# Causal masks of the short query blocks by TensorE, with the diagonal tiles first in each head

## The diff under test

For the blocks s = 0, 1, 2 the diagonal tile's score product is split in two, its first 128 columns apart from the others, and a second product accumulates into those 128 columns: the identity times `lowb`, which is -1e9 where the key lies behind the query and 0 elsewhere. The multiplication of PT by the triangle is gone for these blocks; the five longer blocks keep it on GpSimd. For s > 0 a head now begins with its diagonal tiles, in turn with three full tiles in the scores (d, k, d, k, d, k, then the other full tiles); the value products take each such pair the other way round (k, d). The value product's start and stop flags follow the new first and last tile. The rounds of the buffer placement start their search at seeds 15, 30 and so on, where it was 0.

```diff
--- before.py
+++ after.py
@@ -307,8 +307,8 @@
         return op
 
 
-    def place(self, times=None):
-        for seed in range(200):
+    def place(self, times=None, first=0):
+        for seed in range(first, first + 200):
             plan = self._place(seed, times)
             if isinstance(plan, list):
                 return plan
@@ -560,6 +560,7 @@
 GAPCAP = 40
 GAPTIME = 5.0
 ROUNDS = 4
+SEED = 15
 
 
 def bcast(v, dims):
@@ -623,6 +624,7 @@
     identb = S.buf("identb", 128, BF16, pin=True)
     trib = S.buf("trib", 128, BF16, pin=True)
     onesb = S.buf("onesb", 2, BF16, pin=True)
+    lowb = S.buf("lowb", 128, BF16, pin=True)
     mhalf = S.buf("mhalf", 4, pin=True)
     half = S.buf("half", 4, pin=True)
     zero1 = S.buf("zero1", 1, pin=True)
@@ -730,6 +732,7 @@
         load_ada(ch)
     cp("dve", identb.v, identf.v, [identf], [identb])
     cp("dve", trib.v, trif.v, [trif], [trib])
+    ts("dve", lowb.v, trif.v, -1.0, ALU.add, 1e9, ALU.mult, [trif], [lowb])
     ms("dve", onesb.v, 1.0, [onesb])
     ms("dve", mhalf.v, -0.5, [mhalf])
     ms("dve", half.v, 0.5, [half])
@@ -1433,12 +1436,23 @@
         ffn_load(loads[si])
         ym = rg["ym"]()
         q0 = s * 512
-        items = []
+        items, later, first_last = [], [], {}
         for h in range(8):
-            items += [(h, kb, ((0, kb, 0),)) for kb in range(4 * s)]
-            items.append((h, 4 * s, ((0, 4 * s, 0),)))
-            items.append((h, 4 * s + 1, ((0, 4 * s + 1, 128),)))
-            items.append((h, 4 * s + 2, ((0, 4 * s + 2, 256), (256, 4 * s + 3, 384))))
+            ks = [(h, kb, ((0, kb, 0),)) for kb in range(4 * s)]
+            ds = [(h, 4 * s, ((0, 4 * s, 0),)), (h, 4 * s + 1, ((0, 4 * s + 1, 128),)),
+                  (h, 4 * s + 2, ((0, 4 * s + 2, 256), (256, 4 * s + 3, 384)))]
+            n = len(items)
+            if s:
+                for d, k in zip(ds, ks):
+                    items += [d, k]
+                    later += [k, d]
+                items += ks[3:]
+                later += ks[3:]
+            else:
+                items += ds
+                later += ds
+            ends = later[n], later[-1]
+            first_last[h] = ends
         nL, nF = len(items), len(fill)
         done = 0
 
@@ -1449,26 +1463,31 @@
             t = k0 // 4
             cols = 0
             for o, kb, c0 in parts:
-                mm([(PS[bk][:, o:o + 512 - c0], KT[t][h // 4].v[0:96, h % 4 * 512 + (kb % 4) * 128:h % 4 * 512 + (kb % 4 + 1) * 128],
-                     Qcur.v[0:96, h * 512 + c0:(h + 1) * 512], True, True, {})],
-                   [(KT[t][h // 4], h), (KT[t][h // 4], "pe"), (Qcur, (h, 0)), (Qcur, (h, 1))], [PSB[bk]])
+                kt, q = KT[t][h // 4].v[0:96, h % 4 * 512 + (kb % 4) * 128:h % 4 * 512 + (kb % 4 + 1) * 128], Qcur.v[0:96, h * 512 + c0:(h + 1) * 512]
+                lst = [(PS[bk][:, o:o + 512 - c0], kt, q, True, True, {})]
+                if kb >= 4 * s and s < 3:
+                    lst = [(PS[bk][:, o + 128:o + 512 - c0], kt, q[:, 128:], True, True, {})] if c0 < 384 else []
+                    lst += [(PS[bk][:, o:o + 128], kt, q[:, 0:128], True, False, {}), (PS[bk][:, o:o + 128], identb.v, lowb.v, False, True, {})]
+                mm(lst,
+                   [(KT[t][h // 4], h), (KT[t][h // 4], "pe"), (Qcur, (h, 0)), (Qcur, (h, 1)), identb, lowb], [PSB[bk]])
                 cols = o + 512 - c0
             return it, bk, PT(), cols
 
         def emit_E(x):
             (h, k0, parts), bk, pt, cols = x
             act(pt.v[:, 0:cols], PS[bk][:, 0:cols], AF.Exp, [PSB[bk]], [pt], scale=SCALE)
-            if k0 >= 4 * s:
+            if k0 >= 4 * s >= 12:
                 n = len(parts)
                 v = bcast(pt.v, [[256, n], [1, 128]])
-                tt("dve" if s < 3 else "pool", v, v, bcast(trib.v, [[0, n], [1, 128]]), ALU.mult, [pt, trib], [pt])
+                tt("pool", v, v, bcast(trib.v, [[0, n], [1, 128]]), ALU.mult, [pt, trib], [pt])
 
         def emit_PV(x, ab):
             (h, k0, parts), bk, pt, cols = x
             t = k0 // 4
             for o, kb, c0 in parts:
                 vo = (kb % 4) * 768 + (h // 2) * 192 + (h % 2) * 64
-                mm([(PS[ab][:, c0:512], Vt[t].v[:, vo:vo + 128], pt.v[:, o:o + 512 - c0], kb == 0, kb == 4 * s + 3, {})], [Vt[t], pt], [PSB[ab]])
+                mm([(PS[ab][:, c0:512], Vt[t].v[:, vo:vo + 128], pt.v[:, o:o + 512 - c0], x[0] is first_last[h][0] and o == 0,
+                     x[0] is first_last[h][1] and (o, kb) == parts[-1][:2], {})], [Vt[t], pt], [PSB[ab]])
 
         pair_t = {}
 
@@ -1492,19 +1511,19 @@
                 tt("pool", ym.v[:, p * 512:(p + 1) * 512], Y.v, N.v, ALU.mult, [Y, N], [(ym, p)])
 
         heads_acc = {}
-        ahead = []
+        ahead = {}
         for i in range(nL + LOOK):
             if i < nL:
                 x = emit_S(items[i])
-                ahead.append(x)
+                ahead[items[i]] = x
             if i >= LOOK:
-                y = ahead.pop(0)
+                y = ahead.pop(later[i - LOOK])
                 h = y[0][0]
                 if h not in heads_acc:
                     heads_acc[h] = 3 + accb[0] % 2
                     accb[0] += 1
                 emit_PV(y, heads_acc[h])
-                if y[0][1] == 4 * s + 2:
+                if y[0] is first_last[h][1]:
                     head_end(h, heads_acc[h])
             if i < nL:
                 emit_E(x)
@@ -1609,14 +1628,14 @@
         S0 = Sched()
         record(nc, S0, dr, arena, psum)
         plan, best = S0.place(), None
-        for _ in range(ROUNDS):
+        for k in range(ROUNDS):
             S = Sched(plan)
             S.views = True
             record(nc, S, dr, arena, psum)
             S.schedule()
             if best is None or S.model_time < best[0]:
                 best = (S.model_time, plan)
-            plan = S0.place(S.times()) or best[1]
+            plan = S0.place(S.times(), SEED * (k + 1)) or best[1]
         S = Sched(best[1])
         record(nc, S, dr, arena, psum)
         with nc.Block() as block:
```

## What the kernel has to compute

```python
def block(args):
    q_blk, start = args
    s = jnp.einsum('bhqd,bhkd->bhqk', q_blk, kt, preferred_element_type=jnp.float32) * scale
    q_idx = start + jnp.arange(Q_BLOCK)
    s = jnp.where(k_idx[None, :] <= q_idx[:, None], s, -jnp.inf)
    p = jax.nn.softmax(s, axis=-1).astype(vt.dtype)
    return jnp.einsum('bhqk,bhkd->bhqd', p, vt)
...
# around it
h = rmsnorm(x, pre_norm_mix) * (1 + sc1) + sh1
z = h @ w_in                                  # cq, ckv, kpe and the retention group's q, k, v, g
mix = concat([rmsnorm(mla_group(...)), retention_group(...)]) @ w_out
x = x + g1 * rmsnorm(mix, post_norm_mix)
h = rmsnorm(x, pre_norm_ffn) * (1 + sc2) + sh2
x = x + g2 * rmsnorm((silu(h @ w_gate) * (h @ w_up)) @ w_down, post_norm_ffn)
```

## The kernel as it stood

| | before |
|---|---|
| time, median of 3 | 2063.44 us |
| profiled execution, its own time | 2055.5 us |
| its span on the slowest core | 2053.8 us |
| spans of the 8 cores | 2042.5 to 2053.8 us |
| TensorE (PE) busy | 1919.5 us, 93% |
| ScalarE (ACT) busy | 1036.9 us, 50% |
| VectorE (DVE) busy | 878.7 us, 43% |
| GpSimd (POOL) busy | 658.4 us, 32% |
| chain that ended last | PE 82%, DMA 5%, SP queue 3%, issue 3%, ACT 3%, DVE 2%, POOL 1% |

### Its profile

How to read it: one execution, slowest core, us unless ns; L and a number is a source line. 1 busy time by engine, 2 the same in 40 slices (tenths; PEclk the granted TensorE clock), 3 DMA queues, 4 the chain that set the end, 5 groups by cost and what they waited for, 6 DMA issues and landing times.

```text
span 2053.8 us, 34093 instructions; the slowest of 8 cores (2042.5 to 2053.8 us)
## 1 busy us (share of the span) xinstructions
PE 1919.5 (93%) x9942; PEld 898.2 (44%) x10080; DVE 878.7 (43%) x1789; ACT 1036.9 (50%) x2076; POOL 658.4 (32%) x967
## 2 busy tenths in 40 slices
PE   1789999879999999999988999999999999999998
PEld 1455555434334444443444444444444444444443
DVE  3566777674333545567666523122121313131121
ACT  4555756559999999887785212121211212121111
POOL 2455666442222424355334423030302111020202
PEclk9999999989999999999999999999999999999999
DMA  9766864351001323333437764040211313040101
GB/s 297 238 138 128 202 168 133 113 158 56 34 13 57 91 57 106 88 101 113 132 113 155 185 150 148 1 134 11 90 54 62 82 45 100 11 134 11 62 6 47
DMA packets 112395, 206.52 MB, mean 101 GB/s; under 512 B 59096, under 2 KB 62168, under 8 KB 107992
## 3 DMA queue, kind: packets, MB, share of 16 engines
q1 hardware_dynamic: 108472, 178.65, 27.9%
q0 software_dynamic: 3744, 25.69, 7.8%
HBM read 166.55 MB, written 48.76 MB: 105 GB/s over the span
## 4 chain that ended last, share of the span: by engine, by line
PE 82%; DMA 5%; SPq 3%; issue 3%; ACT 3%; DVE 2%; POOL 1%; POOLq 0%; DVEq 0%; ACTq 0%
PE bank L611 81%; SPq L581 3%; ACT PT L587 1%; PE bank L618 1%; DMA w1f<-w 1%; DMA Wd<-wd 1%; DMA wstage<-wout 1%; DMA yg_scr<-yn 1%; DMA Wu<-wu 1%; DVE PT L590 0%; SPq L584 0%; DMA ckTb<-ck_scr 0%; DMA kpb<-kp_scr 0%; ACT Np L587 0%; POOL bag L590 0%
## 5 line engine op out<-in xcount | busy, mean ns | idle before, releaser
L587 ACT ACTIVATE PT<-bank 128x512 bf16<-128x512 f32 (+1 forms) x1088 | 555.2, 587 | 53.1 <-PE bank L611 48.9
L611 PE MATMUL bank<-Q,KT 96*128 96x512 bf16 (+3 forms) x1152 | 402.3, 364 | 5.7 <-ACT PT L587 2.9
L611 PE MATMUL bank<-PT,V 128*128 128x512 bf16 (+3 forms) x1114 | 381.1, 361 | 16.9 <-DVE PT L590 7.6
L611 PE MATMUL bank<-h2T,Wg 128*128 128x512 bf16 x1408 | 333.5, 379 | 2.5 <-DVE bag L1292 1.5
L587 ACT ACTIVATE sgt<-bank 128x512 bf16<-128x512 f32 x176 | 104.9, 596 | 457.1 <-PE bank L611 438.6
L611 PE MATMUL bank<-h2T,Wu 128*128 128x512 bf16 x1408 | 332.1, 379 | 2.4 <-DVE mixt L598 1.4
L611 PE MATMUL bank<-Wd,h1T 128*128 128x512 bf16 x1376 | 303.0, 379 | 5.5 <-DMA Wd<-wd 3.8
L590 DVE TENSOR_TENSOR h1T<-bank,sgt 128x512 bf16<-128x512 f32 x176 | 121.5, 691 | 379.5 <-PE bank L611 365.1
L611 PE MATMUL bank<-W,hT 128*128 128x512 bf16 (+2 forms) x1263 | 258.9, 358 | 20.1 <-ACT W L587 7.3
L611 PEld LDWEIGHTS bank<-Wd,h1T 128*128 128x128 bf16 x1408 | 137.6, 98 | 170.3 <-issue 5.0
L611 PEld LDWEIGHTS bank<-PT,V 128*128 128x128 bf16 x1152 | 109.8, 97 | 233.4 <-issue 196.0
(11 more groups left out here) (165 smaller groups left out, 2102.7 us busy)
## 6 DMA issues: line engine op xcount, KB each, us to landing
xt<-x SPq DMA_DIRECT2D x64, 512.0 KB, 4.8
x_scr<-xt SPq DMA_DIRECT2D x32, 512.0 KB, 2.6
xa<-x_scr SPq DMA_DIRECT2D x32, 512.0 KB, 3.6
xb<-x_scr SPq DMA_DIRECT2D x32, 512.0 KB
out<-xb SPq DMA_DIRECT2D x32, 512.0 KB
waf<-w_ada SPq DMA_DIRECT2D x4, 2048.0 KB
wadab<-w_ada POOLq DMA_DIRECT2D x8, 1024.0 KB, 10.8
yg_scr<-yn SPq DMA_DIRECT2D x32, 256.0 KB, 9.0
```

The lines of the kernel that those rows point to most:

```text
L587: return OP("act", lambda g: g.activation(out=out, in_=in_, func=func, **kw), r, w)
L611: x = g.matmul(out, lhsT=l, rhs=rh, start=st, stop=sp, **kw)
```

## Expected

The prediction took TensorE to bound the kernel where the change acts, with ScalarE beside it in the long blocks. It set 9 us of new products against 13 us of removed waits, -4 us, and forecast 2057 us, range 2036 to 2075.

## Timing with the edit

The kernel needs nearly the same time, 0.33% less.

| | before | after |
|---|---|---|
| median of 16 runs each | 2062.91 us | 2057.78 us |
| ratio | | 0.9967, 95% interval 0.9951 to 0.9983 |
| profiled execution, its own time | 2055.5 us | 2054.64 us |
| spans of the 8 cores | 2042.5 to 2053.8 us | 2033.8 to 2053.1 us |
| TensorE busy on the slowest core | 1919.5 us | 1937.9 us |

The account below looks back on a forecast made before the run.

Parts of the forecast that it names:

- 13 us of waits removed: On TensorE over all blocks: most waits for masks on VectorE (7.9 us) and GpSimd (4.3), a third of those for exponentials (6.3).
- The waits removed from the short blocks: Short blocks: TensorE's 7.9 us of waits for VectorE's masks must go; over all blocks, a third of 6.3 us for exponentials.
- The price of the mask products: TensorE, short blocks: 96 mask products and 72 split score products cost 5.7 to 13 us, taken as 9.
- The long blocks: Masks stay on GpSimd, but another tile's product goes ahead of the masked one: most of TensorE's 4.3 us wait should go.
- The placement: Whole kernel: the new buffer placement can shift stalls elsewhere by some microseconds either way.
- The way to the slower side: Mask products' weight loads fully exposed, old waits turned into waits for exp: nothing gained, 13 us more, about 2076 us.

## Afterwards

### Why the prediction came out right, and which of its terms did not

**The total.** 2057 us were forecast and 2057.78 measured, with a change of under 1% (ratio 0.9967, 0.9951 to 0.9983). That it came so near is luck. The sum behind it, 9 us of new products against 13 us of waits removed, gives 2059 us from 2063.44, with no term for the other 2; and it is not what happened: larger terms of either sign nearly cancelled.

**The main cause.** In the changed kernel the three short blocks take 171.3 us instead of 188.1, because the masks on TensorE take out the stop between exponential and value product; with only the masks moved and every buffer at its old address they take 171.6. Against these 17 us the long blocks take 534.0 us instead of 522.6, because the new order of the head costs them about 12 us: at equal addresses 517.8 us went to 530.0. The stretch behind attention is 2.0 us longer. The masks alone do not explain that a gain is left. With only the masks moved at the old addresses, 14.6 of their 16.5 us came back behind attention (917.0 to 931.6 us), and the whole stood at 1.0008 of the time before (0.9960 to 1.0056), the mean core at 2045.8 against 2045.9 us. The third term is where the buffers lie: with the seeds of the placement alone changed the kernel took 0.9957 of its time (0.9921 to 0.9992), the mean core 2035.4 instead of 2047.0 us, and with the masks moved as well as the seeds it took 2035.5, no less. So the whole kernel gains from new addresses, gains nothing measurable from the masks by themselves, and loses by the new order. How much the addresses of the changed kernel itself are worth stays open: the kernel before was not run at them.

**The waits removed from the short blocks, forecast at 8 us for the masks and some 2 for exponentials.** The kind was right and the size too small. Beyond the time of TensorE's columns the short blocks took 188.1 - 149.9 = 38.2 us before and 171.6 - 148.0 = 23.6 us with only the masks moved at the old addresses, 14.6 us less. Under the masks' name stood 7.9 us of waits. But TensorE's idle time in that stretch was 23.4 us, 6.1 of it under exponentials, and fell to 8.8 in the change, 2.6 of it under exponentials: more went than the waits by the masks' name.

**The price of the mask products, forecast at 9 us, with a weight load of 97 ns that could not hide behind a product of 59 ns.** It hides. The next product starts 58 ns after a mask product (median), with a 96 ns load for each, so 96 of them cost 96 x 0.058 = 5.6 us. The Trainium skill, "TensorE: Matmul & The Clock Gate", section "Back-to-back issue gap", gives about 81 ns for a sustained stream of 128-column products, each with its weight load, and an estimate from that is 96 x 0.081 = 7.8 us; this trace shows less, 58 ns, and the measurement decides for single mask products between other products.

**The long blocks, forecast to gain most of 4.3 us.** This step failed: they lost 11.4 us. TensorE's waits for GpSimd's masks did fall from 4.3 to 1.3 us, but the runs do not show the order to be the cause: in the old order new seeds alone brought them from 4.9 to 0.5 us on the core compared, and at equal addresses the new order raised them from nothing to 3.7 there. The stretch has two engines near their limit, TensorE busy 99.4 of 100 us and ScalarE 98.4 before, and where TensorE waits, the score products that ScalarE needs next come later. At equal addresses ScalarE's waits for score products in the longest block rose from 4.7 to 14.6 us on the core compared, and with the long blocks put back into the old order, at addresses of that program's own, they took 524.8 us instead of 534.0. The reordering was priced by a wait that it was to remove, not by the waits that it makes or by what these do to the engine beside.

**Behind attention, no term at all.** That attention ends earlier was counted in full. With the masks alone at the old addresses it leaves 7.1 us of fill without a place and lays the chain of the last block's output open: TensorE was idle 5.0 instead of 1.5 of 20 us there. In the change only 2.0 us came back behind attention: its short blocks hold 153.0 us of TensorE's columns where those with the masks alone hold 148.0. The new order has a part in that: at equal addresses it took 3.6 us of columns out of the stretch behind (896.6 to 893.0).

**The placement, forecast as some microseconds either way.** It was noted as noise, and by itself was as large as the whole result. In the longest block, with the same products, new seeds alone gave 10 us: TensorE's idle time fell from 13.0 to 4.4 us on the core compared, and 17.1 us at a granted clock of 0.51, half the full one, went away. The forecast had no term for the clock.

**The way to the slower side, 13 us more through exposed loads and waits for exponentials.** It did not come: the loads hide, and the waits for exponentials fell from 6.3 to 3.7 us.

### What to carry to other kernels

Take the idle time of its stretch as the bound on what a removed stop can give, not the waits under one name, and then look at what runs when the stretch ends earlier: work that filled the stop, and a chain at the end, may take the gain back. Test a reordering separately in each stage; one that helps where TensorE alone is the limit can cost where the next engine is full as well. Where a program places its own buffers, compare at fixed addresses before giving a change of half a per cent to the idea behind it.

### What the runs showed of the hardware

A 128-column product with a weight load of its own, in a stream of longer products, cost little more than its columns: 58 ns from one start to the next (128 columns at 2.4 GHz are 53 ns), beside a load of 96 ns. In the short blocks 96 accumulations of a constant into score tiles therefore cost less on TensorE (5.6 us) than the 7.9 us of waits that the 72 multiplications on VectorE, at 205 ns or more each, had caused under their own name; on the whole kernel, at equal addresses, no gain was left of it.
